# Attention in periods of two pairs of heads: the order of scores, turns and values on TensorE, four score banks, small sums by GpSimd

## The edit

TensorE's order becomes a period of two pairs: scores, scores, turns, values, values, turns. Scores use four banks (0, 1, 4, 5) in place of two; the values of all tiles use bank 6, and turned heads and tokens bank 7. Scores of the first pair are put ahead of the last two products of the key projection. ScalarE writes its squares of the turned heads to a tile in SBUF (where `q_hi` was), scaled, and VectorE sums them there; the square of the sums of probabilities and the addition that makes the variance go from VectorE to GpSimd. The orders on VectorE and ScalarE are written anew to match, batches and weight pieces move to other places in them, and the first products of `w_out` come in another order of banks.

```diff
+        BATCH_BANK = [6, 7, 6, 7, 7, 7, 7, 7]
+        SCORE_BANK = [0, 1, 4, 5]
+        TURN_BANK, VALUE_BANK = 7, 6
...
                 for t in range(8):
+                    pool.wait_ge(p_made, l * 64 + 8 * t + 8)
+                    if t:
+                        pool.wait_ge(o_var, l * 8 + t)
+                    nc.gpsimd.tensor_tensor(S2[:, :], SUM[:, t % 2, :], SUM[:, t % 2, :], ALU.mult).then_inc(o_eps, 1)
+                    pool.wait_ge(o_eps, l * 8 + t + 1)
+                    pool.wait_ge(o_red, l * 8 + t + 1)
+                    nc.gpsimd.tensor_tensor(SS[:, 0:HA], SS[:, 0:HA], S2[:, :], ALU.add).then_inc(o_var, 1)
                     pool.wait_ge(o_var, l * 8 + t + 1)
                     nc.gpsimd.tensor_tensor(SR[:, 0:HA], SS[:, 0:HA], NHALF[:, 0:HA], ALU.pow).then_inc(o_rstd, 1)
-                    if t in (2, 4, 5, 6):
-                        piece_lo(l, {2: 18, 4: 19, 5: 20, 6: 21}[t])
-                    if t == 6:
-                        piece_lo(l, 22)
+                    for p in {1: (18,), 5: (19, 20), 6: (21, 22)}.get(t, ()):
+                        piece_lo(l, p)
                 for p in range(23, 29):
                     piece_lo(l, p)
...
+                def batch_hi(i):
+                    b = BATCHES[i]
+                    k = 4 + b // 2
+                    act.wait_ge(bt_full, l * 8 + i + 1)
+                    nc.scalar.activation(batch_out(HH, b), batch_in(i), ACT.Copy,
+                                         scale=GH[:, k:k + 1]).then_inc(bt_hi, 1)
+
+                def head_square(tile):
+                    act.wait_ge(o_turned, l * 8 + tile + 1)
+                    nc.scalar.activation(head_squares(tile),
+                                         B[TURN_BANK][:, :].rearrange("p (k q) -> p k q", q=P), ACT.Square,
+                                         scale=(DH * EPS) ** -0.5).then_inc(o_sq, 1)
+
+                def tile_raw(tile):
+                    act.wait_ge(ot_full, l * 8 + tile + 1)
+                    nc.scalar.activation(raw_out(tile),
+                                         B[TURN_BANK][:, :].rearrange("p (k r c) -> p k r c", k=NP, c=QC),
+                                         ACT.Copy).then_inc(raw_made, 1)
+
+                batch_hi(0)
+                batch_hi(1)
+                for m in range(16):
+                    if m % 2 and m >= 5:
+                        tile_raw((m - 5) // 2)
+                    for i in {1: (2,), 2: (5,), 3: (7,)}.get(m, ()):
+                        batch_hi(i)
+                    if m:
+                        probs(4 * m)
+                        if m == 1:
+                            batch_hi(3)
+                        turned_odd(4 * m - 1)
+                        probs(4 * m + 1)
+                    if m % 2 and m >= 3:
+                        head_square((m - 3) // 2)
+                    for i in {1: (4,), 2: (6,)}.get(m, ()):
+                        batch_hi(i)
+                    probs(4 * m + 2)
+                    probs(4 * m + 3)
+                    for p in {6: (18,), 14: (19, 20)}.get(m, ()):
+                        piece_hi(l, p)
+                    turned_odd(4 * m + 1)
+                turned_odd(63)
+                piece_hi(l, 21)
+                piece_hi(l, 22)
+                tile_raw(6)
+                head_square(7)
+                mixed_hi(0)
+                tile_raw(7)
                 for p in range(23, 26):
                     piece_hi(l, p)
                 mixed_hi(1)
...
+                def logits(t):
+
+                    tile, h = divmod(t, 8)
+                    dve.wait_ge(s_full, l * 64 + t + 1)
+                    if t >= 4:
+                        dve.wait_ge(pt_full, l * 64 + t - 3)
+                    if h % 4 == 0:
+                        dve.wait_ge(bias_landed[BIAS_BUF[tile]][h // 4], l * 48 + 16 * BIAS_NTH[tile])
+                    dve.sem_inc(dve_passed, 1)
+
+                    nc.vector.tensor_tensor_reduce(
+                        L[:, t % 4, :], B[SCORE_BANK[t % 4]][:, 0:NKEY], BIAS[BIAS_BUF[tile]][:, h, :], -1.0, 3e38,
+                        ALU.add, ALU.min, NM[:, t % 4:t % 4 + 1]).then_inc(l_made, 1)
+
                 for b in range(8):
+                    if b == 7:
+                        logits(0)
+                        logits(1)
                     dve.wait_ge(acc_full, l * 40 + 32 + b + 1)
                     nc.vector.scalar_tensor_tensor(out=KR_[:, b // 2, half(b % 2)], in0=B[b][:, :],
                                                    scalar=DH ** -0.5, in1=RM[:, b % 2, :],
...
+                def head_sums(tile):
+
+                    dve.wait_ge(o_sq, l * 8 + tile + 1)
+                    if tile:
+                        dve.wait_ge(o_rstd, l * 8 + tile)
+                    else:
+                        dve.wait_ge(hs_norm, l * 2 + 2)
+                    nc.vector.tensor_reduce(SS[:, 0:HA].rearrange("p (k r) -> p k r", k=NP),
+                                            head_squares(tile).rearrange("p k (r d) -> p k r d", d=DH),
+                                            AX_X, ALU.add).then_inc(o_red, 1)
+
...
+                def heads_copy(tile):
+                    dve.wait_ge(pv_done, l * 64 + 8 * tile + 8)
+                    if tile:
+                        dve.wait_ge(ot_full, l * 8 + tile)
+                    nc.vector.tensor_copy(OC[:, :, :], B[VALUE_BANK][:, :].rearrange("p (k q) -> p k q", q=P))\
+                        .then_inc(o_copied, 1)
+
+                def head_norms(tile):
+                    dve.wait_ge(o_rstd, l * 8 + tile + 1)
+                    nc.vector.scalar_tensor_tensor(
+                        out=OT[:, :, :], in0=B[TURN_BANK][:, :].rearrange("p (h d) -> p h d", d=DH),
+                        scalar=EPS ** -0.5, in1=SR[:, 0:HA].rearrange("p (h a) -> p h a", a=1)
+                        .to_broadcast([P, HA, DH]), op0=ALU.mult, op1=ALU.mult).then_inc(o_norm, 1)
+
+                key_rest(7)
+                for m in range(16):
+                    if m % 2 and m >= 3:
+                        heads_copy((m - 3) // 2)
+                    if m:
+                        logits(4 * m)
+                        logits(4 * m + 1)
+                        for i in {1: (2, 3), 2: (5,), 3: (7,)}.get(m, ()):
+                            batch_lo(i)
+                        turned_even(4 * m - 2)
+                    if m % 2 == 0 and m >= 4:
+                        head_norms((m - 4) // 2)
+                    logits(4 * m + 2)
+                    logits(4 * m + 3)
+                    for i in {0: (0, 1), 1: (4,), 2: (6,)}.get(m, ()):
+                        batch_lo(i)
+                    if m % 2 and m >= 3:
+                        head_sums((m - 3) // 2)
+                    turned_even(4 * m)
+                turned_even(62)
+                head_norms(6)
+                heads_copy(7)
+                head_sums(7)
+                head_norms(7)
+                mixed_lo(0)
                 mixed_lo(1)
 
...
+                            if g == 4 and b == 7 and k == 6:
+                                scores(0)
                             mm = product(k, b)
                         mm.then_inc(acc_full, 1)
...
-                    if i:
-                        pe.wait_ge(l_made, l * 64 + 2 * i)
+                    if i >= 2:
+                        pe.wait_ge(l_made, l * 64 + 2 * i - 2)
+                    elif i:
+                        pe.wait_ge(k_raw, l * 8 + 6)
                     else:
...
                     if c == 0:
-                        if tile >= 2:
-                            pe.wait_ge(o_red, l * 8 + tile - 1)
+                        if tile:
+                            pe.wait_ge(o_copied, l * 8 + tile)
                         else:
+                            pe.wait_ge(bt_lo, l * 8 + 3)
                     for n in range(3):
                         for e in range(2):
                             h = 2 * c + e
-                            mm = nc.tensor.matmul(B[4 + tile % 2][e * DH:(e + 1) * DH, c * P:(c + 1) * P],
+                            mm = nc.tensor.matmul(B[VALUE_BANK][e * DH:(e + 1) * DH, c * P:(c + 1) * P],
                                                   VB[j % 2][:, rr + n, h * DH:(h + 1) * DH],
...
                 pe.wait_ge(const_landed, 2 * 16)
-                for i in range(33):
-                    if i < 32:
-                        scores(i)
-                    if i == 8:
-                        turn_heads(0)
-                    if i >= 2:
-                        values(i - 2)
-                    if i >= 10 and i % 4 == 2:
-                        turn_tokens((i - 10) // 4)
-                    if i >= 1:
-                        turn_probs(2 * (i - 1))
-                        turn_probs(2 * (i - 1) + 1)
-                    if i < 8:
+                def turn_pair(i):
+                    turn_probs(2 * i)
+                    turn_probs(2 * i + 1)
+
+                for m in range(16):
```

(121 more changed lines are left out.)

3 lines of the change are left out of this document (removed).

## The program it belongs to

```python
def neighbourhood_attention(q, k, v, rpb):
        ...
        sc = jnp.einsum('bjqhd,bkjnhd->bhjqkn', q_row, k_band).astype(jnp.float32) * scale
        ...
        logits = (sc + bias[None]).reshape(b_, h, nqb, kw, kh * band)
        p = jax.nn.softmax(logits, axis=-1).reshape(b_, h, nqb, kw, kh, band).astype(v.dtype)
        o = jnp.einsum('bhjqkn,bkjnhd->bjqhd', p, v_band)

def head_rms_norm(y, g):
    ...
    yf = yf * lax.rsqrt(jnp.mean(yf * yf, axis=-1, keepdims=True) + EPS)

        mix = head_rms_norm(jnp.concatenate([mix_a, mix_b, mix_c], axis=-1), head_norm_g[l])
        x = x + mix @ w_out[l]
```

## The kernel as it stood

| | |
|---|---|
| median of 3 runs | 2078.26 us |
| profiled execution | 2078.43 us, its span 2076.6 us |
| granted TensorE clock, share of full speed | 0.999 |
| TensorE busy | 2051.6 us (99%) |
| VectorE busy | 1434.8 us (69%) |
| ScalarE busy | 828.6 us (40%) |
| GpSimd busy | 222.2 us (11%) |
| chain that ended last | TensorE 92%, VectorE 5% |
| first and last start of the turns of probabilities | 227.6 and 1336.6 us (two layers) |

### One profiled run, no edit

The page is one execution under the profiler, slowest core; times in us unless marked ns, Lnnn a source line. Parts: engine busy times, 40 slices in busy tenths (PEclk is TensorE's granted clock), DMA queues, the critical chain, the costliest instruction groups (busy, mean ns, idle before and its releaser), DMA issues.

```text
span 2076.6 us, 27785 instructions
## 1 busy us (share of the span) xinstructions
PE 2051.6 (99%) x10316; PEld 1695.7 (82%) x10316; DVE 1434.8 (69%) x2352; ACT 828.6 (40%) x1466; POOL 222.2 (11%) x103
## 2 busy tenths in 40 slices
PE   8999999999999999999999999999999999999998
PEld 7888778888888888888898887788878888888887
DVE  6323783789877778787833338747988777777877
ACT  4221683452333333444612227734433333334443
POOL 1331023300000000000033300331000000000000
PEclk9999999999999999999999999999999999999999
DMA  5221433224323236633221314441243323384333
GB/s 182 71 92 61 143 111 127 88 71 165 135 102 112 96 111 253 198 97 99 76 84 61 102 41 143 142 143 48 89 173 127 106 97 105 114 301 125 97 97 122
DMA packets 111061, 244.41 MB, mean 118 GB/s; under 512 B 13648, under 2 KB 18640, under 8 KB 110672
## 3 DMA queue, kind: packets, MB, share of 16 engines
q1 hardware_dynamic: 97056, 214.32, 32.0%
q10 hardware_dynamic: 13872, 28.31, 3.7%
HBM read 191.73 MB, written 50.86 MB: 117 GB/s over the span
## 4 chain that ended last, share of the span: by engine, by line
PE 92%; DVE 5%; issue 1%; ACT 1%; DMA 1%; ACTq 0%; POOL 0%; DVEq 0%
PE bank L1798 28%; PE bank L1800 28%; PE bank L1799 27%; PE bank L1975 2%; PE bank L1956 2%; PE bank L1942 2%; DVE s_lo L1188 1%; DVE t_lo L1464 0%; PE bank L1997 0%; PE bank L1890 0%; DMA w_g<-in_wg 0%; PE bank L1919 0%; PE bank L1990 0%; PE bank L2015 0%; DVE hid_cu L1577 0%
## 5 line engine op out<-in xcount | busy, mean ns | idle before, releaser
L1798 PE MATMUL bank<-t_hi,s_hi 128*128 128x512 f32 (+1 forms) x1336 | 517.3, 387 | 2.9 <-DVE hid_cu L1577 1.5
L1799 PE MATMUL bank<-t_lo,s_hi 128*128 128x512 f32 (+1 forms) x1336 | 516.4, 387 | 0.0
L1800 PE MATMUL bank<-t_hi,s_lo 128*128 128x512 f32 (+1 forms) x1336 | 516.3, 386 | 0.0
L1798 PEld LDWEIGHTS bank<-t_hi,s_hi 128*128 128x128 f32 x1336 | 250.9, 188 | 55.8 <-DVE hid_cu L1577 2.4
L1800 PEld LDWEIGHTS bank<-t_hi,s_lo 128*128 128x128 f32 x1336 | 250.9, 188 | 51.0
L1799 PEld LDWEIGHTS bank<-t_lo,s_hi 128*128 128x128 f32 x1336 | 250.9, 188 | 50.7
L663 POOL TENSOR_TENSOR w_lo<-w_raw,w_hi 128x1024 fp32r<-128x1024 f32 x65 | 161.2, 2490 | 954.9 <-ACT w_hi L744 813.0
L1798 PE MATMUL bank<-b_hi,s_hi 128*128 128x512 f32 x528 | 205.9, 390 | 0.1
L1800 PE MATMUL bank<-b_hi,s_lo 128*128 128x512 f32 x528 | 205.5, 389 | 0.0
L1799 PE MATMUL bank<-b_lo,s_hi 128*128 128x512 f32 x528 | 205.4, 389 | 0.0
L1798 PE MATMUL bank<-h_hi,w_hi 128*128 128x512 f32 x512 | 200.8, 392 | 0.0
(11 more groups left out here) (218 smaller groups left out, 3202.6 us busy)
## 6 DMA issues: line engine op xcount, KB each, us to landing
w_g<-in_wg SPq DMA_DIRECT2D x44, 512.0 KB, 3.6
w_u<-in_wu SPq DMA_DIRECT2D x44, 512.0 KB, 4.4
t_raw<-hidden_t SPq DMA_DIRECT2D x88, 256.0 KB, 2.6
bias<-in_bias SPq DMA_DIRECT2D x24, 768.0 KB, 6.0
w_raw<-in_win SPq DMA_DIRECT2D x34, 512.0 KB, 3.9
t_raw<-hidden_b SPq DMA_DIRECT2D x66, 256.0 KB, 2.6
hidden_b<-hid_g SPq DMA_DIRECT2D x60, 256.0 KB, 2.0
hidden_t<-hid_x SPq DMA_DIRECT2D x44, 256.0 KB, 2.0
```

What stands on the lines that cost most here:

```text
L1798: nc.tensor.matmul(bank, lh, rh, start=start, stop=False)
L1799: nc.tensor.matmul(bank, lh, rl, start=False, stop=False)
L1800: return nc.tensor.matmul(bank, ll, rh, start=False, stop=stop)
```

## On the chip

The kernel needs nearly the same time, 0.18% more.

The changed kernel took 2082.83 us (median of 14 runs, 2080.33 to 2083.77), the kernel before 2078.77 us (14 runs, 2076.56 to 2079.52): a ratio of 1.0018, 95% interval 1.0011 to 1.0025. So it is slower, by 4.1 us. The profiled execution took 2081.86 us, its span is 2080.0 us; the kernel before had 2076.6. Of the runs behind the times in this document one, of the first experiment's kernel, was slow (8093.94 us, at a mean granted clock of 0.242), and its median is the same with and without it.

What follows compares the result with a forecast made beforehand. TensorE was taken to bound the middle of attention: 11.8 us from fewer changes of kind plus 2 us of logits waits, about 14 us at most, less 2 to 3 us for waits, giving 2067.0 us, range 2062.0 to 2074.0.

Steps and rivals of the forecast that it cites:

- TensorE sets the pace in the middle of attention: From 280 to 300 us TensorE was busy 20.00 of 20 us, so the order of its matmul kinds counts there.
- every change of kind costs about 0.1 us or more: On TensorE, going between scores, values and turns; six changes become four in two pairs, saving 0.37 us a period, 11.8 us.
- What was taken for the values, 0.17 us: On TensorE, putting two pairs' values together was assumed to save about the same as for scores, 0.17 us.
- Waits for the logits go, worth 2 us: With four score banks, scores need not wait for logits just made; 2 us of 3.5 us counted as saved.
- ScalarE and VectorE go from some 80% to some 87% busy in the middle of attention: The period, at least 4.72 us, gets some 7% shorter, so both engines get busier.
- GpSimd's small operations hide: Two operations a tile, between sums of squares and normed heads, unpriced; expected to hide as that chain has over a period.
- I take 2 to 3 us back for waits there and around the end of attention.: Loss of 2 to 3 us for waits in the first periods and around the end of attention.
- nearly no slack: ScalarE and VectorE in the first periods of attention, where the batches are turned and written out twice.
- The strongest way to the other side: ScalarE late with second probabilities; TensorE waits some 0.6 us in each of 32 periods, ending near 2085 us; slower given 0.05.

Runs made afterwards that it cites:

- the first experiment: Changed kernel with the batches' rests put ahead of the period's first logits in periods 1 to 3: 2076.01 us, ratio 0.9984 to the kernel before.

## Review

### Why the prediction was wrong

The prediction was 2067.0 us, 2062 to 2074, with a chance of 0.86 of faster by over 0.2%. Measured were 2082.83 us beside 2078.77 for the kernel before: slower by 0.18% (0.11 to 0.25%), where the band within 0.2% had been given 0.09.

**The main cause** is how the batches of the two other mixes stand in the new order. A batch is turned by TensorE into a bank, and ScalarE writes out its rounded part and VectorE its rest; there are 8 in each layer, all at the start of attention. With the batches left out of both kernels, the change made the kernel 11.8 us faster (2071.01 to 2059.20 us). With them it makes it 4.1 us slower. The loss is at the start: the first 8 of a layer's 32 pairs of heads took 26.8 and 29.1 us in the two layers in place of 20.9, 14.1 us more in all, while the rest of attention took 11.8 us less. (1.1 us of both is work that moved from the one to the other.) These 14.1 us come apart into four: 1.1 us of moved work, 3.7 us by an order, 2.5 us by the clock, and 6.8 us more.

*The order, 3.7 us (1.85 a layer at full clock).* Four banks for scores leave one bank for most batches, and the engines' orders then form a ring. TensorE doesn't turn the next batch, nor anything that stands behind it, before VectorE has written out the last one's rest. VectorE has that rest behind logits (and ScalarE one rounded part behind an exponential of them), and these need scores that TensorE makes only after earlier batches. TensorE waited 10.5 us for rests in the two layers, 5.9 of them in this ring, in the second to fourth period (a period is two pairs), and 4.6 in the first period. With the batches' rests put ahead of the period's logits on VectorE, and nothing else but one exponential moved behind one batch on ScalarE, those waits fell from 10.5 to 5.3 us and the kernel took 2076.01 us, ratio 0.9984 (0.9975 to 0.9993) to the kernel before; part of these 6.8 us is the clock, whose slow stretch became shorter in the second layer. With one group of scores put ahead of the third batch on TensorE it took 2077.44 us. The same instructions are done in both, so this part is order and not load.

*The clock, 2.5 us.* In the first period TensorE worked 1.7 of 4 us, and right after that the granted clock stood at 0.5 for 3.41 us in the first layer and 10.24 us in the second. With 14 matmuls a layer thrown away in the waits it stayed at 1.00, and the kernel took 2078.11 us in place of 2082.83. In the profiled executions the first 8 pairs became 0.06 us shorter in the first layer and 2.41 us in the second: where the slow matmuls ended in another wait their slowness cost nothing. The Trainium skill, on the page "TensorE: Matmul & The Clock Gate", section "Terms", prices a slow stretch by its length times the share of the clock that is missing. By it the estimate is 1.7 us for the first layer and 5.1 us for the second. The measured 0.06 and 2.41 us decide: TensorE also waited in or right behind these stretches, and the rule gave too much. That page's section "HAM oscillation — how this bites in real kernels" tells of waits for DMA that send the clock down; here the wait was for a bank, and the clock fell likewise.

*The rest, 6.8 us (3.4 a layer).* It is there with the rests moved ahead and the clock held up by matmuls thrown away, and without batches it is gone. That it is the load of the first period is argued, not shown: four batches are turned there at once, VectorE and ScalarE were both busy 4.00 of 4 us, and the chain that ended last ran over them for 7.3 us. No kernel was run with the batches spread one to a pair again.

Point by point:

- **TensorE sets the pace in the middle of attention, and every change of kind costs about 0.1 us or more.** Right in kind, too large in size. Four heads' scores took 1.28 us, forecast 1.28. The values of two pairs took 1.57 us after turns of probabilities and 1.46 after turned heads, forecast 1.45 for both. So a tile (two periods) went from 10.28 to 9.68 us: 0.30 us a period where 0.37 was forecast, 9.6 us over 32 periods in place of 11.8. What was taken for the values, 0.17 us, was 0.05 and 0.16. The Trainium skill has the same in "TensorEngine Tiling (Array Packing)", section "Key Properties": a change of the tiling mode drains TensorE. The trace agrees in the time that a change costs, as the scores run on 64 rows, the turns on 128 x 128 and the values on 128 x 64, and matmuls of one kind followed each other in 0.17 to 0.18 us where two kinds were 0.28 apart.
- **Waits for the logits go, worth 2 us.** Right: 3.5 us of them in all before, none among the waits after.
- **ScalarE and VectorE go from some 80% to some 87% busy in the middle of attention.** Not so: in the stretch from 280 to 300 us they were busy 15.86 and 16.50 of 20 us, 79% and 83%, against 15.89 and 16.21 before.
- **GpSimd's small operations hide.** Right: the two took 0.20 us each, the power 1.64 us as before, and in 14 of 16 tiles VectorE came to the scaling of the heads behind them without idle time. In the last tile of each layer it waited 2.1 us for the power, and TensorE did not wait for it.
- **"I take 2 to 3 us back for waits there and around the end of attention."** This is the step that failed. It was a flat allowance, made from the mean busy share of ScalarE and VectorE. The start alone took back 5.9 and 8.2 us in the two layers, 14.1 in all (13.0 without the moved work). The end of attention took nothing back, it gave 1.64 us a layer. The forecast saw that the first periods had "nearly no slack", and priced them by load alone, and too low even so. Only the first waits, in the first period, came with both of them full, as four batches are turned there at once; in the window after it VectorE was busy 2.15 and ScalarE 2.35 of 4 us, and soon after it TensorE waited again, 1.49 us. The order and the clock were not in the sum at all.
- **The strongest way to the other side** was put at ScalarE's second exponentials in each of the 32 periods. That wait came once a layer, 0.64 us each, for a copy of turned probabilities by ScalarE near the end of attention, and not in 32 periods. The late link was VectorE's rest of a batch, in the first four periods of a layer. That the time came out on this side of the forecast owes nothing to this mechanism.

### What to carry to other kernels

When an order is rewritten, its steady part and its start are two forecasts. For the start, write down for each buffer that is reused who frees it and what stands ahead of that instruction on its own engine; a ring through two engines' orders costs time though none of them is full, and no busy share shows it. A buffer that others wait for is best freed ahead of work that itself waits. If TensorE must idle for a moment, look at the granted clock in windows of a few us right behind, not in the strip of the profile's page, and multiply a slow stretch into a cost only where no wait follows it.

### What the runs showed of the hardware that was not expected

- A wait of 1.85 us with one of 0.43 us shortly behind it was followed by the clock at 0.5 in both layers, in the changed kernel and in the one with the rests moved. With waits of 1.13, 0.44 and 1.76 us in the same place it stayed at 1.00 in the profiled execution, but 6 of the 11 runs of that kernel have the mean clock of 0.997 that goes with a fall. How long it stayed low differed for nearly the same instructions: 3.41 us in the first layer, 10.24 us in the second.
- A batch's rounded part or rest took 1.15 to 1.2 us for the first four batches, which are written in strides of eight elements, and 0.7 us for the others, which are written in a row.
- Throwing 28 matmuls of 128x512 into waits made the kernel 4.7 us faster by the medians (2082.83 to 2078.11 us); 2.5 us of it can be seen in attention in the two traces.
